# Output norm of a hybrid decoder block: seven squared chunks summed on GpSimd before TensorE's ones product

**Profiler page.** How to read it: one execution, slowest core, us unless ns; L and a number is a source line. 1 busy time by engine, 2 the same in 40 slices (tenths; PEclk the granted TensorE clock), 3 DMA queues, 4 the chain that set the end, 5 groups by cost and what they waited for, 6 DMA issues and landing times.

```text
span 1087.5 us, 16641 instructions; the slowest of 8 cores (1079.5 to 1087.5 us)
## 1 busy us (share of the span) xinstructions
PE 1010.2 (93%) x5221; PEld 481.5 (44%) x5317; DVE 511.4 (47%) x775; ACT 498.6 (46%) x807; POOL 456.6 (42%) x470
## 2 busy tenths in 40 slices
PE   4798869879999999999999999999999999999997
PEld 1343324334444445444444454444444454474456
DVE  2878959864655414236554142355651432440013
ACT  3778856685545533234455232344554333233211
POOL 1243225546439844025288531152786320426400
PEclk9989989989999999999999999999999999999999
DMA  8899988445969994485476844763777465569632
GB/s 180 232 238 173 201 153 136 104 178 133 192 135 163 164 222 118 155 276 160 109 141 140 189 109 167 257 199 96 155 147 166 116 173 212 119 115 165 158 105 78
DMA packets 25924, 174.78 MB, mean 161 GB/s; under 512 B 2896, under 2 KB 5072, under 8 KB 6992
## 3 DMA queue, kind: packets, MB, share of 16 engines
q0 software_dynamic: 8976, 73.93, 41.6%
q1 hardware_dynamic: 16000, 93.50, 25.6%
q10 hardware_dynamic: 864, 6.29, 1.4%
HBM read 229.28 MB, written 27.26 MB: 236 GB/s over the span
## 4 chain that ended last, share of the span: by engine, by line
PE 75%; DVE 7%; issue 6%; ACT 4%; POOL 3%; DMA 2%; another core or an unknown queue 2%; DVEq 0%; ACTq 0%; SPq 0%; POOLq 0%
PE psF L894 18%; PE psF L881 15%; PE psP L717 10%; PE psP L739 9%; PE psF L717 4%; PE psF L840 3%; PE psX L832 2%; PE psY L832 2%; DVE sb_R L1495 2%; DMA sb_wring<-wblk 2%; PE psF L739 2%; PE psS L707 2%; PE psP L873 1%; PE psF L873 1%
## 5 line engine op out<-in xcount | busy, mean ns | idle before, releaser
L881 PE MATMUL psF<-sb_h,sb_wring 128*128 128x512 bf16 x957 | 219.9, 379 | 3.5 <-ACT sb_rl L1216 2.2
L894 PE MATMUL psF<-sb_hid,sb_wring 128*128 128x512 bf16 x902 | 207.7, 379 | 1.3
L1949 POOL TENSOR_TENSOR sb_hid<-sb_rl 128x512 bf16<-128x512 f32 x128 | 137.5, 1078 | 127.9 <-ACT sb_rl L1216 127.7
L717 PE MATMUL psP<-sb_h,sb_wring 128*128 128x512 bf16 x593 | 149.2, 387 | 16.0 <-DVE sb_h L1445 10.5
L739 PE MATMUL psP<-sb_wring,sb_h 128*128 128x512 bf16 x576 | 139.7, 382 | 13.7 <-DVE sb_q_r L1522 8.2
L881 PEld LDWEIGHTS psF<-sb_h,sb_wring 128*128 128x128 bf16 x976 | 95.0, 98 | 118.9 <-issue 5.3
L1216 ACT ACTIVATE sb_rl<-psF 128x512 f32<-128x512 f32 x124 | 73.6, 596 | 140.8 <-PE psF L881 107.9
L894 PEld LDWEIGHTS psF<-sb_hid,sb_wring 128*128 128x128 bf16 x928 | 88.3, 98 | 98.6
L717 PEld LDWEIGHTS psP<-sb_h,sb_wring 128*128 128x128 bf16 x608 | 59.7, 99 | 96.0 <-issue 32.0
L1609 DVE TENSOR_TENSOR sb_x<-psF,sb_x 128x512 f32<-128x512 f32 x53 | 36.5, 689 | 134.2 <-PE psF L894 121.2
L739 PEld LDWEIGHTS psP<-sb_wring,sb_h 128*128 128x128 bf16 x592 | 57.4, 98 | 83.0 <-issue 17.4
(11 more groups left out here) (224 smaller groups left out, 1455.4 us busy)
## 6 DMA issues: line engine op xcount, KB each, us to landing
sb_wring<-scr SPq DMA_DIRECT2D x67, 1024.0 KB, 6.6
sb_wring<-wblk POOLq DMA_DIRECT2D x52, 1024.0 KB, 10.9
scr<-wblk POOLq DMA_DIRECT2D x13, 1024.0 KB, 17.6
sb_x<-xt SPq DMA_DIRECT2D x10, 1024.0 KB, 16.4
outT<-sb_x ACTq DMA_DIRECT2D x6, 1024.0 KB, 6.1
scr<-sb_wring SPq DMA_DIRECT2D x5, 1024.0 KB, 28.8
sb_x<-xt POOLq DMA_DIRECT2D x2, 1280.0 KB, 9.0
sb_x<-xt SPq DMA_DIRECT2D x4, 512.0 KB, 7.2
```

The lines of the kernel that those rows point to most:

```text
L717: ins = pe.matmul(out, lhsT=w3[:, c, cols], rhs=h1(st)[:, c, :], start=(c == 0), stop=(c == 7))
L881: ins = pe.matmul(out, lhsT=w3[:, c, (u % 4) * 128:(u % 4 + 1) * 128], rhs=H[1][:, c, :], start=(c == 0), stop=(c == 7))
L894: ins = pe.matmul(out, lhsT=w3[:, f, :], rhs=hid[:, f, :], start=(f == 0), stop=(f == 31))
L1949: p.tensor_tensor(out=hid[:, u, :], in0=rl[u % 2], in1=rl[u % 2], op=ALU.mult).then_inc(sems["p_hid"], 1)
```

**Starting point.**

- time, median of three runs: 1090.06 us (1088.38 to 1091.27)
- time of the profiled execution: 1089.04 us
- span of its slowest core: 1087.5 us (cores 1079.5 to 1087.5)
- TensorE busy: 1010.2 us, 93% of the span
- VectorE, ScalarE, GpSimd busy: 511.4, 498.6, 456.6 us
- chain that ended last: TensorE 75%, VectorE 7%, issue 6%, ScalarE 4%, GpSimd 3%, DMA 2%
- ones products in full width and halves (L707): 36.9 us busy in 108 records into psS
- GpSimd pair sums (L1941 out of rl): 30.4 us busy in 24 records, 1266 ns each

**Reference program.**

```python
def rmsnorm(x, g):
    xf = x.astype(jnp.float32)
    y = xf * lax.rsqrt(jnp.mean(xf * xf, axis=-1, keepdims=True) + EPS)
    return (y * g.astype(jnp.float32)).astype(x.dtype)

def reference(x, ...):                       # x: (4, 4096, 1024) float32, one layer
    h = rmsnorm(x, norm1_g)
    xa, ga, q, k, v, gr, sa, sb = jnp.split(h @ w_in, offsets, axis=-1)
    ...                                      # RG-LRU branch ya, retention branch yb
    m = jax.nn.sigmoid(sa) * (ya @ w_a) + jax.nn.sigmoid(sb) * (yb @ w_b)
    x = x + m @ w_out
    x = x + jnp.square(jax.nn.relu(rmsnorm(x, norm2_g) @ w1)) @ w2
    return rmsnorm(x, norm_f_g)              # the output norm, "nf" in the kernel
```

**Modification.** The output norm of tiles 4 to 6 has two pieces instead of five: chunks 0 to 6 as one, and chunk 7. ScalarE squares chunk 0 into one float32 buffer and every later one into a second; GpSimd adds the second to the first after each, and the last add writes bfloat16. TensorE takes this sum after step 31 of `f2`, where it took parts after steps 10, 18, 26 and 29. The other norms keep their pieces; their counters are renamed.

```diff
 def pieces(nm, st):
-    if nm == "n1" and st > NST or nm in ("n2", "nf"):
+    if nm == "nf":
+        return (tuple(range(7)), (7,))
+    if nm == "n2" or nm == "n1" and st > NST:
         return ((0, 1), (2, 3), (4, 5), (6,), (7,))
     return tuple((c,) for c in range(8))
...
             for j in range(8):
                 do("sa", st, j)
                 if j == 0:
-                    do("nf", st - 1, 4)
+                    do("nf", st - 1, 1)
...
         for z in range(32):
             do("f2", st, z)
-            if z in (10, 18, 26, 29):
-                do("nf", st, (10, 18, 26, 29).index(z))
+            if z == 31:
+                do("nf", st, 0)
...
         part = pieces(nm, st)[i]
-        (single_no if len(part) == 1 else pair_no)[nm, st, i] = len(single_no if len(part) == 1 else pair_no)
+        if len(part) == 1:
+            single_no[nm, st, i] = len(single_no)
+        else:
+            for c in part:
+                added_no[nm, st, c] = len(added_no)
+            for c in part[1:]:
+                sum_no[nm, st, c] = len(sum_no)
...
                 x = xT[st % 2][:, c, :]
-                if len(parts[i]) == 2:
-                    n = pair_no[nm, st, i]
-                    if i > 0:
+                if len(parts[i]) > 1:
+                    part = parts[i]
+                    n = sum_no[nm, st, part[1]] + max(part.index(c) - 1, 0)
+                    if i > 0 or part.index(c) > 1:
                         q.wait_ge("p_sq", n)
                     elif nm == "nf":
                         q.wait_ge("p_hid", 32 * (st - NST) + 32)
...
-                    a.activation(out=pair_place(nm, st)[c % 2], in_=x, func=AF.Square).then_inc(sems["a_pr"], 1)
+                    a.activation(out=pair_place(nm, st)[min(part.index(c), 1)], in_=x, func=AF.Square).then_inc(sems["a_pr"], 1)
                     return
...
-            def pair_sum(nm, st, i):
-                n, k = pair_no[nm, st, i], stat_no[nm, st, i]
+            def square_sum(nm, st, c):
+                parts = pieces(nm, st)
+                i = next(n for n, part in enumerate(parts) if c in part)
+                k = stat_no[nm, st, i]
                 one, two = pair_place(nm, st)
-                q.wait_ge("a_pr", 2 * n + 2)
-                if k >= 3:
+                q.wait_ge("a_pr", added_no[nm, st, c] + 1)
+                if c != parts[i][1]:
+                    q.wait_ge("p_sq", sum_no[nm, st, c])
+                if c == parts[i][-1] and k >= 3:
                     q.wait_ge("pe_st", k - 2)
-                p.tensor_tensor(out=sqb[:, k % 3, :], in0=one, in1=two, op=ALU.add).then_inc(sems["p_sq"], 1)
+                p.tensor_tensor(out=sqb[:, k % 3, :] if c == parts[i][-1] else one, in0=one, in1=two,
+                                op=ALU.add).then_inc(sems["p_sq"], 1)
...
                 for t in range(4):
                     if nx:
                         state_decay(nx, t)
-                        if t >= 1:
-                            pair_sum("nf", st, t - 1)
+                        for c in ((), (1, 2), (3,), (4, 5))[t]:
+                            square_sum("nf", st, c)
                         ret_gate(nx, t)
                         if t < 2:
                             decayed_k(nx, t + 2)
                     load_blocks(walk_pos["f2", st, 4 * t + 3])
+                if nx:
+                    square_sum("nf", st, 6)
```

More of the change, by code:

```diff
@@ L386, in build_nc @@
     single_no = {}
-    pair_no = {}
+    added_no = {}
+    sum_no = {}
     for nm, st, i in stat_no:
         part = pieces(nm, st)[i]
-        (single_no if len(part) == 1 else pair_no)[nm, st, i] = len(single_no if len(part) == 1 else pair_no)
+        if len(part) == 1:
[5 more added lines that the diff above has]
+                sum_no[nm, st, c] = len(sum_no)
     def squared(nm, st, i):
         u = (nm, st, i)
-        return ("a_sq", single_no[u] + 1) if u in single_no else ("p_sq", pair_no[u] + 1)
+        return ("a_sq", single_no[u] + 1) if u in single_no else ("p_sq", sum_no[nm, st, pieces(nm, st)[i][-1]] + 1)
     def pair_place(nm, st):
@@ L2013, in merge @@
                     if st < LAST and j in (2, 4, 5):
-                        pair_sum("n1", st + 1, (2, 4, 5).index(j))
+                        square_sum("n1", st + 1, (1, 3, 5)[(2, 4, 5).index(j)])
                 if st == LAST:
@@ L2018, in merge @@
                     return
-                pair_sum("n2", st, 0)
+                square_sum("n2", st, 1)
                 load_blocks(walk_pos["wo", st, 3])
-                pair_sum("n2", st, 1)
-                pair_sum("n2", st, 2)
+                square_sum("n2", st, 3)
+                square_sum("n2", st, 5)
                 load_blocks(walk_pos["wo", st, 7])
```

**Effect.** Run time stayed within half a per cent, down by 0.23%.

The changed kernel takes 1087.82 us (median) where the kernel before takes 1090.12 us. Taken over the executions in the faster of the chip's two states alone (medians 1087.66 and 1090.08 us), the ratio is 0.9977 with a 95% interval of 0.9970 to 0.9984: faster by 0.23%, or 2.5 us, and by no less than 0.16%.

What follows compares the result with a forecast made beforehand. TensorE was taken to bound the kernel in the MLP's second product; nine stat sums fewer at 0.21 us save 1.9 us, the added GpSimd adds nothing: 1090.06 − 1.9 = 1088.1 us, between 1085.5 and 1090.8.

Steps and rivals of the forecast that it cites:

- A product costs its distance to the next start, not its record: MLP's second product: a stat sum costs 0.21 us, not its record's 0.38; nine removed give 1.9 us, or 0.17%.
- TensorE's instructions follow one another without a gap: MLP's second product: TensorE bounds the kernel there, so what leaves its list should leave the time.
- chunk 7's sum keeps its order: After the change, chunk 7's sum, the norm and the store keep their order: 1090.06 − 1.9 = 1088.1 us.
- The gate behind chunk 2's add: GpSimd's retention gate: starts 0.7 us later, ends near 422.6; TensorE transposes its result 3 us later still.
- The adds cost nothing: GpSimd: three more adds a tile, each 1.27 us, where it mostly waits for data; nothing should reach TensorE.
- The strongest way to slower: A late add a tile holds the retention gate some 5 us; TensorE loses 2 us a tile, about 1094 us; slower: 0.07.
- The fourth tile is untouched: Last of the four tiles: it works in halves, so the change takes no sums away there.

**Why the prediction was right, and what it sized too small.**

What was forecast was 1088.1 us, a gain of 1.9 us or 0.17%; measured were 1087.82 us and a gain of 0.23%, 2.5 us. The forecast range, 1085.5 to 1090.8 us, also contains the time of the kernel before, 1090.06, so that the measured time lies in it says little; the stretches of the trace say more. The main cause is as forecast: TensorE bounds the kernel in the second MLP product, and nine ones products of 0.21 us left its list. Each of the three products' stretches fell from 63.26 to 62.61 us, 0.65 us or three times 0.215 us, 1.94 us in all. With nine products on data of no use put back, and the additional adds kept, the stretches were 63.26 us again and the whole took 1092.31 us where the kernel before took 1092.93 (ratio 0.9984 to 1.0002).

- *A product costs its distance to the next start, not its record.* The record says 0.38 us, and nine of those would be 3.4 us; the stretches show 0.215 us each, at a granted clock of 1.00. The Trainium skill, "Perfetto Trace Analysis", section "Tensor Engine Instruction (MATMUL, LD_WEIGHTS)", says that the end of a TensorE record is estimated and not observed; these records, which overlap, agree. By "TensorE: Matmul & The Clock Gate" of the Trainium skill, section "Wait — 56ns, not 53.3ns?", starts of products of 512 columns lie 215.7 ns apart at the full clock; the 0.215 us of this trace agree.
- *TensorE's instructions follow one another without a gap.* Within the second MLP product that held; right behind it there was one gap a tile, and its end is a term that the sum left out. Chunk 7's product came 1.88 us after the next tile's first `sa` step had started, though that step takes 1.73: it waited for chunk 7's square, which ended 0.14 us ahead of it. The forecast said that chunk 7's sum keeps its order, and didn't ask whether its product waited. The change put one product behind step 31, the last of the second MLP product, ahead of it, and the 0.15 us were gone in each tile. Moving one product there in the kernel before, with nothing else changed, removed the same wait; taking the sum of seven chunks one step earlier in the changed kernel brought 0.10 of the 0.15 us back. In the stretches of tiles 5 and 6 this makes 0.14 and 0.18 us; with the 1.94 us that is 2.26 of the 2.57 us that the stretches lost.
- *The gate behind chunk 2's add starts later and is not missed.* It was to start 0.7 us later, with 3 us of slack. Counted from the start of the second MLP product it starts at 27.57 us instead of 26.90, 0.67 us later, and it ended 3.0 us ahead of its transposes.
- *The adds cost nothing.* They do so because TensorE takes their sum after step 31, 3.9 us after it is there. This reason was only half in the forecast, which named the slack and not that the move made it: with each pair sum done twice and the products left where they were, TensorE waited for the first doubled sum, and a tile's product took 0.3 to 0.65 us longer.
- *The strongest way to slower*, a late add that holds the gate by 5 us, did not come about in any kernel.
- *The fourth tile is untouched.* It is not. Its stretch is 0.31 us shorter (120.15 for 120.46), though it loses no product. Two things meet there. In the three kernels with the norm in two pieces the fourth square of its first half starts late (0.85 us after its add, where others take 0.57), and in the three with five pieces the fifth; with the fourth late, TensorE's wait of 0.54 us ahead of the fifth ones product (six cores of the kernel before) shrinks to 0.18 us or less on every core of the changed kernel. And the lead from the covered wait lasted only then: moved alone, with five pieces, the one product gave this tile nothing (120.49), and with two pieces the sum taken one step earlier cost it 0.14 (120.29). The late square stands at the same place in ScalarE's list in every core and kernel, and the change lengthens the list ahead of it by three waits. Why an instruction at that place starts late, the trace doesn't tell, and no run changed the place alone.

**What to carry to other kernels.**

Where one engine's list sets the time, count what an instruction costs from one start to the next, and look at the first instruction behind the stretch as well: a product that must wait a little for the last result is the place for one that is ready. Here that move alone was worth the wait in two of three tiles. An add on an idle engine is free by the distance between its end and the place in the list that takes it, so moving the taker later is part of the change and not a detail. And instructions added to or taken from one engine's list move what stands behind them: look for differences of a few tenths in places that the change doesn't touch.

**What the hardware showed beyond that.**

In the kernel before, two of eight cores took 1.0 us longer for the last tile's stretch than the rest (121.50 and 121.60 for 120.40 to 120.53). Stretches of core 0 there (us, TensorE busy, granted clock, DMA share, GB/s):

```profile
940.00:943.00 3.00, 1.35 (x11) 1.00 0.95 164
943.00:944.30 1.30, 1.00 (x10) 0.93 1.00 202
944.30:947.80 3.50, 3.50 (x19) 0.54 1.01 183
947.80:950.00 2.20, 1.94 (x19) 1.00 1.11 197
```

TensorE had been busy 1.35 of 3.00 us, waiting for GpSimd's merge sum; then the granted clock was 0.54 for 3.5 us, almost all of it at the lower level (1.2 GHz), and came back. Core 4 had been busy 1.65 of 3.30 us in the same place and kept 1.00. The same slow level was there on three cores with the nine products put back and two with one product moved, and on none of the changed kernel, so in single executions it comes and goes, and a stretch should be compared by the median of its cores.
